# Expert gate and up weights loaded as one 8 MB unit over eight ring halves instead of two 4 MB units

**Trace summary.** The page is one execution under the profiler, slowest core; times in us unless marked ns, Lnnn a source line. Parts: engine busy times, 40 slices in busy tenths (PEclk is TensorE's granted clock), DMA queues, the critical chain, the costliest instruction groups (busy, mean ns, idle before and its releaser), DMA issues.

```text
span 1127.9 us, 11607 instructions
## 1 busy us (share of the span) xinstructions
PE 1068.1 (95%) x5118; PEld 558.4 (50%) x5118; DVE 237.1 (21%) x462; ACT 95.7 (8%) x161; POOL 47.4 (4%) x34
## 2 busy tenths in 40 slices
PE   8999999999999999999999999989899989999994
PEld 7888884654545454545343434343433333343442
DVE  0182113412121212212121211212121211120224
ACT  0021100101001010101010100000101000010101
POOL 3900000000000000000000000000000000000002
PEclk9999999899999999999999999999999999999997
DMA  9963867499999999999999999999999999999992
GB/s 291 413 247 124 341 234 271 186 404 430 428 432 432 429 427 432 431 432 429 427 431 433 431 432 429 430 433 428 432 429 433 432 427 429 429 433 433 425 418 83
DMA packets 28069, 436.80 MB, mean 387 GB/s; under 512 B 3537, under 2 KB 4113, under 8 KB 6545
## 3 DMA queue, kind: packets, MB, share of 16 engines
q1 hardware_dynamic: 27616, 435.80, 91.9%
q10 hardware_dynamic: 400, 0.23, 0.1%
HBM read 434.74 MB, written 1.05 MB: 386 GB/s over the span
## 4 chain that ended last, share of the span: by engine, by line
PE 57%; DMA 39%; DVE 2%; issue 0%; SPq 0%; DVEq 0%; ACT 0%
DMA arena<-in_w_gu_dram 39%; PE bank L878 21%; PE bank L657 12%; PE bank L921 9%; PE wide L852 5%; PE bank L844 2%; PE bank L863 1%; PE bank L758 1%; PE bank L765 1%; PE bank L889 1%; DMA arena<-in_w_in_dram 1%; PE bank L909 1%; PE bank L820 0%; DVE stats L1134 0%; DVE xs L1131 0%
## 5 line engine op out<-in xcount | busy, mean ns | idle before, releaser
L878 PE MATMUL bank<-arena,feat 128*64 128x512 f32 x2048 | 471.2, 608 | 35.4 <-DMA arena<-in_w_gu_dram 35.3
L878 PEld LDWEIGHTS bank<-arena,feat 128*64 128x64 f32 x2048 | 206.1, 140 | 284.2 <-issue 179.4
L921 PE MATMUL bank<-arena,work 128*64 128x512 f32 x1024 | 228.2, 598 | 0.5
L921 PEld LDWEIGHTS bank<-arena,work 128*64 128x64 f32 x1024 | 72.6, 137 | 140.2 <-issue 127.4
L1239 DVE TENSOR_SCALAR work<-bank 128x512 f32<-128x512 f32 x32 | 22.1, 692 | 426.6 <-PE bank L878 426.6
L657 PE MATMUL bank<-feat,arena 128*128 128x256 f32 x448 | 98.4, 380 | 0.3 <-DMA arena<-in_w_in_dram 0.3
L657 PEld LDWEIGHTS bank<-feat,arena 128*128 128x128 f32 x448 | 84.5, 190 | 12.9 <-issue 1.1
L1271 DVE COPY feat<-bank 64x512 f32<-64x512 f32 x32 | 22.0, 689 | 238.0 <-PE bank L909 238.0
L852 PE MATMUL wide<-feat,work 128*128 128x512 f32 x136 | 62.9, 605 | 0.9 <-DVE feat L1271 0.9
L586 ACT ACTIVATE bank<-work 128x512 f32<-128x512 f32 x32 | 19.2, 601 | 477.4 <-DVE work L1239 477.4
L844 PEld LDWEIGHTS bank<-work,xs 128*128 128x128 f32 x480 | 54.7, 192 | 9.4 <-issue 9.4
(11 more groups left out here) (134 smaller groups left out, 423.3 us busy)
## 6 DMA issues: line engine op xcount, KB each, us to landing
arena<-in_w_gu_dram SPq DMA_DIRECT2D x44, 4096.0 KB, 44.1
arena<-in_w_down_dram SPq DMA_DIRECT2D x22, 4096.0 KB, 44.7
arena<-in_w_gu_dram SPq DMA_DIRECT2D x22, 2048.0 KB, 18.7
arena<-in_w_gu_dram SPq DMA_DIRECT2D x24, 1024.0 KB, 8.7
arena<-in_w_down_dram SPq DMA_DIRECT2D x9, 2048.0 KB, 16.2
arena<-in_w_down_dram SPq DMA_DIRECT2D x16, 1024.0 KB, 15.4
arena<-in_w_in_dram SPq DMA_DIRECT2D x14, 1024.0 KB, 22.3
arena<-in_w_gu_dram SPq DMA_DIRECT2D x4, 3072.0 KB, 44.1
```

What stands on the lines that cost most here:

```text
L878: mm = pe.matmul(ps[half * CAP:(half + 1) * CAP, :], xg[:, k, i, :], w[:, col:col + 512], start=(k == 0 and j == 3), stop=(last and j < 3))
L921: mm = pe.matmul(down_ps[part:part + CAP, :], actT[:, k % 4, k // 4, :], w[:, (k % 2) * D + half * 512:(k % 2) * D + (half + 1) * 512], st ...
```

**Old kernel.**

- time, median of 3: 1131.9 us (1131.49 to 1133.18)
- profiled execution: time / span: 1129.77 us / 1127.9 us
- TensorE matmul busy: 1068.1 us, 95% of the span
- DMA, mean over the span: 387 GB/s, 436.80 MB
- chain that ended last: PE 57%, DMA 39%, DVE 2%
- TensorE waiting for gate and up weights at L878: 35.3 us in 21 waits, longest 2.9 us

**Reference program.**

```python
def expert_block(args):
    e, tok = args
    xb = ht_pad[tok]
    gu = xb @ w_gu[e] + b_gu[e]            # w_gu: (32, 1024, 2048)
    gate = jnp.minimum(gu[:, :D_FF], SWIGLU_LIMIT)
    up = jnp.clip(gu[:, D_FF:], -SWIGLU_LIMIT, SWIGLU_LIMIT)
    act = (up + 1) * (gate * jax.nn.sigmoid(SWIGLU_ALPHA * gate))
    return act @ w_down[e] + b_down[e]     # w_down: (32, 1024, 1024)
```

**Modification.** The host lays out gate and up weights with eight blocks of rows in one piece, 64 KB for each partition. From expert 6 to expert 30 the eight places of gate and up are one load of 8 MB, split only where it passes the end of the ring; the 4 MB of down stay one load. The 1 MB and 2 MB loads of the other experts keep their sizes, and take their slices out of the new layout. The order of the matmuls and of the places is as it was.

```diff
-GU_K = 4
+GU_K = 8
 DN_K = 8
 UNITS = PER // 2
 FIRST_ONES = HALVES + 5
-FIRST_FOURS = 6
+FIRST_LONG = 6
@@ def unit(e, j):
     g = PER * e + j
     if g < FIRST_ONES or e == NE - 1 and j >= KD:
         size = 1
-    elif e < FIRST_FOURS or e == NE - 1:
+    elif e < FIRST_LONG or e == NE - 1:
         size = 2
     else:
-        size = 4
-    first = j - j % size
-    pos = (g - j % size) % HALVES
+        size = KD if j < KD else PER - KD
+    first = 0 if j < KD and size == KD else j - j % size
+    pos = (g - j + first) % HALVES
     if pos + size > HALVES:
         split = HALVES - pos
         first, size = (first, split) if j - first < split else (first + split, size - split)
@@ in block.sync
             def span(e, j, n):
-                i = j % 4
-                src = gu_v[e, j // 4] if j < KD else dn_v[e, 0]
+                i = j if j < KD else j - KD
+                src = gu_v[e, 0] if j < KD else dn_v[e, 0]
                 return src[:, i * HALF:(i + n) * HALF]
```

**After the run.** New time over old: 1.0062, so slower.

The changed kernel takes 1139.4 us (median of 4, 1137.45 to 1140.34) beside 1132.1 us before: ratio 1.0062, 95% interval 1.0046 to 1.0078, slower by 7.3 us. Timed a second time, in another job, it took 1136.7 us beside 1133.3 us, ratio 1.0044, interval 1.0022 to 1.0066. The two intervals overlap; both lie above 1. The change is a small loss, and its size is known only roughly.

The account below looks back on a forecast made before the run. The load queue was taken to bound the time, with TensorE's chain behind expert 30's landing. Sum: 1131.9 before + 6.9 later start + 0.5 queue gap - 1 better streaming = 1138.3 us, range 1135.0 to 1141.5.

Parts of the forecast that it names:

- the main term of the sum: At expert 30, all gate and up matmuls start only after the full 8 MB land: 13.95 - 7.09 = 6.9 us added.
- For most experts it costs nothing.: Before the end, TensorE needing all eight places costs most experts nothing, since it waits less later.
- Hardly a gap at the first 8 MB load.: Place freed about 338.7 us, load ahead lands at 340.4: queue gap 0 to 1 us, 0.5 in the sum.
- Longer pieces give back about 1 us.: Over some 725 us of stream, loads run half to one GB/s faster, giving back about 1 us.
- The forecast's other side: In the stream, 64 KB pieces raise the rate 1%: last units land 7 us earlier, about 1131 us; chance of faster 0.04.

**Why the prediction was right.**

The forecast was 1138.3 us, slower, for one reason: the last expert with long loads begins its gate and up work only when all 8 MB are there. The measured time is 1139.4 us, and that reason is the cause. How near the two numbers come is partly luck: one term was missing from the sum, and in a second timing the loss was 3.5 us and not 7.3.

**The main cause.** The loads run without a gap at about 430 GB/s, so the end of the kernel depends on what TensorE still has to do once the last long gate and up unit (expert 30's) has landed. Before, half of that unit was already multiplied by then. Profile of the kernel before:

```profile
1056.95 7.03 PE L878 MATMUL bank<-arena,feat 128*64 128x512 f32 x31
1064.53 7.09 PE L878 MATMUL bank<-arena,feat 128*64 128x512 f32 x32 [0.55 <-DMA arena<-in_w_gu_dram]
```

Profile of the changed kernel:

```profile
1066.79 13.95 PE L878 MATMUL bank<-arena,feat 128*64 128x512 f32 x64 [0.79 <-DMA arena<-in_w_gu_dram]
```

From the landing to the last of these matmuls it is 7.1 us before and 14.0 us after, and behind them TensorE meets no wait for a load to the end. This 6.9 us was the main term of the sum; a second profile of the changed kernel shows 14.5 us in place of 14.0. It was shown from both sides: with the old layout and the old loads, and only a longer wait ahead of expert 30, the kernel took 1140.0 us (ratio 1.0065; 1.9 us of it are a lowered clock behind that wait); with the changed kernel but experts 25 to 30 in 4 MB loads it took 1133.1 us (ratio 1.0005), though 19 experts kept the 8 MB loads.

**"For most experts it costs nothing."** Right: up to expert 24 the 8 MB loads cost nothing measurable once the last six are short. Each expert needs about 26 us of TensorE and 29 us of stream, so starting half a unit later only shortens the wait before the next expert. TensorE stays late by that half unit all along, and the time is lost only where the stream ends.

**"Hardly a gap at the first 8 MB load."** Right in one profile, a little too low in another. The forecast put 0 to 1 us, with 0.5 in the sum, because the queue would still have a load under way when the first 8 MB load is issued. It was issued at 340.2 us, while the load ahead of it landed at 344.4 us, and it landed 19.3 us behind that one, as the two 4 MB loads had done before (340.4 to 359.8 us, 19.4 us). In a second profile of the changed kernel it was 20.9 us, 1.5 us more than before.

**"Longer pieces give back about 1 us."** Right in size and a little too low, but shown for the larger load and not for the longer piece as such. From the landing of expert 6's gate and up to that of expert 30's, 302 MB later, both profiles of the changed kernel took 703.0 us, the kernel before 704.7 us: 1.7 us less. With the new layout but 4 MB loads it took 704.4 us, so the layout by itself gives at most 0.3 us of this. Whether the rest comes from 64 KB in one piece for each partition or from having fewer loads, no run tells apart. The forecast's other side, a rate 1% higher, did not come about: it rose by 0.2%. (By the forecast's own terms 1% would have given about 1132 us, and not 1131.) The Trainium skill (DMA: Bandwidth & Descriptors, "Where 436 GB/s comes from") puts the ceiling of the path into SBUF at 435.2 GB/s; the long stretch agrees, with 428.5 GB/s before and 429.6 after (302 MB over its length), while short windows scatter about that figure. The same section has the HBM side bind such loads at about 358 GB/s; the stream measured here, on one core, is well above that, and the measurement decides.

**What the sum had not counted.** The tail of the changed kernel was 1.3 to 1.5 us shorter (55.0 and 54.8 us beside 56.3). In the kernel before, the last down matmuls ran partly at a lowered clock after a 2.30 us wait for VectorE, and took 8.49 us; in the changed kernel, after the same wait, 7.09 us at full clock. The kernel before (these matmuls, and a window in which the granted clock, the third number from the end, was 0.50), and then the changed kernel:

```profile
1101.69 8.49 PE L921 MATMUL bank<-arena,work 128*64 128x512 f32 x32
...
1101.60:1104.00 2.40, 2.40 (x7) 1.32 (x9) 0.03 (x1) 0.60 (x1) 0.00 (x0) 0.50 0.52 213
```

```profile
1110.80:1113.00 2.20, 2.19 (x10) 0.77 (x12) 0.00 (x0) 0.29 (x1) 0.00 (x0) 1.00 0.00 0
```

All other kernels with a profile here showed the slower form, 8.08 to 8.78 us. Why the changed kernel escapes it stays open. The other way, the longer waits lower the clock of the matmuls behind them, as told below. The profiled execution also happened to be 4.0 us late before the first 8 MB load; with the layout alone changed that showed too (3.4 us) and the time was 1132.4 us, so it isn't the change. Without these 4.0 us the terms that belong to the change add up to 3.8 us in this profile and to 5.7 us in a second one, beside the 6.4 us of the forecast. The medians lie on both sides: 7.3 us above the kernel before in one timing, 3.5 us in another (5.0 us by its ratio of 1.0044). So that the sum came within 1.1 us of the first median is partly luck.

**Where the experiments corrected the picture.** The last long expert's size isn't the whole story. With expert 30 alone in 4 MB loads, and the other long experts in 8 MB, the kernel took 1135.4 us beside 1136.7 us for the changed kernel in the same job, not 6.9 us less. A single long wait at the end puts the full loss in; a single short unit doesn't take it out, as TensorE comes to it late already and catches up by only 0.6 to 4 us for each expert. With the last six experts in 4 MB loads it did catch up: the first two of them ran without a wait. Whether one short unit gains 1 or 3 us stays open; the intervals overlap.

**What to carry to other kernels.**

Where a stream of loads sets the pace, count the work that still lies behind the landing of the last large unit: a larger unit costs there what can no longer be multiplied while it lands, here 4 MB or 6.9 us, and nothing measurable in the middle of the stream. To get it back, several units before the end must become smaller, enough that the idle time ahead of each adds up to the lateness. Larger loads gave little back in a stream this full: going from 4 MB to 8 MB gained 1.7 us in 705. To see so small an effect, measure from landing to landing over a long stretch that begins behind the part that scatters; a stretch that began one load earlier hid it here.

**What the runs showed of the hardware.**

The price of a wait can be more than the wait. The 64 matmuls of one expert's gate and up take 13.95 us; after a wait of 9.20 us they took 15.87 us, with a granted clock of 0.50, the level of 1.2 GHz, in the first 4 us. Of the shorter waits some had this effect and some hadn't: 16.87 us after a wait of 3.97, 15.42 after 2.70, but 13.95 after 2.84 and after 0.79. So the length of the wait alone does not tell the price: the wait of 3.97 us cost more behind it than the one of 9.20. In a stream-bound stretch this is hidden by the next wait, which becomes shorter (2.70 us, then 0.79 us, in turn); at the end it adds to the time, 1.9 us in the kernel with the old loads and only a longer wait ahead of expert 30. The Trainium skill (TensorE: Matmul & The Clock Gate, "HAM oscillation — how this bites in real kernels") describes kernels in which a wait for loads sends TensorE back to the low clock, so that the next block starts cold; the trace agrees, with 0.50 behind the wait of 9.20 us.

The size of the loads hardly moved the full stream. On one core, with the queue kept filled, 302 MB from landing to landing took 704.4 to 704.7 us in 4 MB loads (three profiles) and 703.0 us with gate and up in 8 MB loads (four profiles, in two of them with the last expert in 4 MB): 428.5 to 428.7 GB/s beside 429.6.
